# An encoder block on eight cores: FFN input rows 2064 bytes apart instead of 2052, gate segments of 344, 344 and 338 columns instead of 342, 342 and 342

## The chip, the cores and the metric

The kernel runs on all 8 NeuronCores of one Trainium2 chip. The metric is device time in microseconds (us), taken on the slowest core. The median of three timed runs of the kernel before is 1382.93 us (1381.81 to 1383.27).

## The reference, cut to what matters

One layer of a hybrid encoder block, batch 2, 4096 tokens, width 2048, feed-forward width 5632. Each core takes 1024 tokens and a halo.

```
h = rms_norm(x, attn_norm_w)
q, k, v, gate_b, gate_c, u = split(h @ w_in)
attn = banded_attention(q, k, v, sinks)
conv = gate_b * dwconv3(gate_c * u)
x = x + concat(rms_norm(attn), rms_norm(conv)) @ w_out
h = rms_norm(x, ffn_norm_w)
g = dwconv3(h @ w_gate)                 # width-3 convolution along the tokens
x = x + (silu(g) * (h @ w_up)) @ w_down
return rms_norm(x, final_norm_w)
```

The change touches the feed-forward part alone (the last three lines before the return). The gate projection needs the neighbouring tokens too, because of the convolution: 1026 columns (tokens) per core, where the up projection needs 1024.

## The kernel before, in words

Every activation lies in the on-chip memory as channels (128 partitions) by tokens (columns), so tokens are the moving columns of each matmul and the weights are its stationary 128x128 block. All tiles are views of one byte arena with fixed offsets. Five instruction streams, one per engine, are written out by hand and tied together by semaphores; no scheduler decides anything.

The stages in the order of time on TensorE (PE):

- Key and value projections of the input tile `h1T` (rows of 1282 bf16 columns, 2564 bytes apart). The four key matmuls of a step (L518) move 320 or 321 columns of `h1T`, each into another PSUM bank; the value matmuls (L529) move 256 columns of the weights `wkv`, whose rows start at multiples of 16 bytes, two after another into one bank.
- The other input projections (L553): 96 segments of 342 or 343 columns, each 16 matmuls in a row into one bank, one for each 128-channel step `kc`. Attention runs between them.
- The output projection (L608), 16 blocks; for each `kc` three matmuls of 342 columns of `mixT` (rows 2052 bytes apart), each into another bank.
- The feed-forward part, 44 chunks of 128 hidden channels. Chunk c runs `gate(c)`, 48 matmuls (L672): 16 steps `kc`, in each three segments of 342 columns of `h2T` into the banks 4, 5 and 6. Then `up(c)`, 32 matmuls (L692): 16 steps, in each two pieces of 512 columns of `h2T` into banks 0 and 1. `h2T` is a tile of 16 rows, one per `kc`, of 1026 bf16 columns, 2052 bytes apart. After chunks 11, 22 and 33 follows `down` for the eleven chunks before (L712): 352 matmuls of 512 columns of `actb`, whose rows are 1024 columns long (2048 bytes apart), eleven in a row into one bank. The last `down` (L751) is cut into token parts so that the final norm (L723, L728) can follow part by part.

On VectorE (DVE) and ScalarE (ACT) each chunk has a chain: DVE scales the gate sums by the per-token norm `r2bc` out of PSUM into `gbuf` (L1147 for the left halo column, L1148 for the 1026 others through the view `thirds`, which takes the same number of columns from each of three banks); ACT starts the convolution (L921); DVE adds two taps (L1151, L1154); ACT applies silu (L924); DVE scales once more (L1157) and multiplies with the up sums in banks 0 and 1 (L1162), which ends the chunk in `actb`.

What orders PE against that chain: `gate(c)` waits until L1148 of chunk c-1 has emptied the gate banks (`s.f2` at 6(c-1)+2), `up(c)` waits until L1162 of chunk c-1 is through (`s.f2` at 6c), and the last `down` waits at its eleventh matmul for L1162 of the last chunk. Between `gate(0)` and `up(0)` stand three fp32 matmuls (L680) whose column sums give the norm: ACT computes it (L910 to L917), DVE zeroes or keeps its two halo values (L1139), and only then can the chain of chunk 0 begin.

The weights come over GpSimd's DMA queue into six slots (`gub`, L421) and two to four buffers (`wdb`, L429), each load issued when its slot has been read.

Of the kernel before, what the change touches and what calls it, by code (L numbers as in the profile page):

```python
# [5 lines left out]
F32 = mybir.dt.float32  # L6
BF16 = mybir.dt.bfloat16
AF = mybir.ActivationFunctionType
ALU = mybir.AluOpType
# [7 lines left out]
NQ = TOK + 2  # L17
# [10 lines left out]
A0 = 2688  # L28
XRES = A0
H2T = XRES + 65664  # L30
MIXT = H2T + 32832
REST = MIXT + 32832
ARENA = REST + 78476
H1T = A0
# [7 lines left out]
R1BC = RSTDBC + 8208  # L42
assert R1BC + 5136 <= MIXT
KRAW = SQ
# [21 lines left out]
assert SQX + 3 * 2568 <= PBUF  # L66
ACT0 = MIXT
WDB = ACT0 + 45056
GBUF = WDB + 22528
ABUF = GBUF + 4108  # L70
R2BC = ABUF + 4104
SEG = 342
GUB = REST + 49152
assert R2BC + 4104 <= GUB
SM_IDENT = 0
SM_ONES = 256
SM_PAR = 512
# [22 lines left out]
GATE_BANK = 4  # L100
# [62 lines left out]
def gslot(c, k):  # L163
    return (2 * c + k + 3) % 6


class Mem:


    def __init__(self, arena, ps):  # L170
        self.arena = arena
        self.ps = ps
        cv = self.view
        self.ident = cv(SM_IDENT, [128], BF16)
        self.ones = cv(SM_ONES, [128], BF16)
        self.par = cv(SM_PAR, [NPAR], F32)
        self.st = cv(SM_ST, [126], F32)
        self.hf = cv(SM_HF, [2], F32)
        self.onesf = cv(SM_ONESF, [128], F32)
        self.epsT = cv(SM_EPS, [1], F32)  # L180
        self.h1T = cv(H1T, [16, EXT], BF16)
        self.h1flat = cv(H1T, [16 * EXT], BF16)
        self.qT = cv(QT, [8, NQ], BF16)
        self.kT = cv(KT, [2, 1408], BF16)
        self.vtok = cv(VTOK, [11, 256], BF16)
        self.vraw = cv(VRAW, [11, 256], F32)
        self.diag = cv(KRAW, [10, 128], F32)
        self.diag2 = cv(KRAW + 5120, [2], F32)
        self.sq = cv(SQ, [8, NQ], BF16)
        self.rstdbc = cv(RSTDBC, [2, NQ], F32)  # L190
        self.r1bc = cv(R1BC, [1284], F32)
        self.kraw = cv(KRAW, [2, EXT], F32)
        self.xb = [cv(MIXT + 2568 * i, [642], F32) for i in range(NXB)]
        self.mixT = cv(MIXT, [16, NQ], BF16)
        self.wob = cv(WBUF, [8, 16, 128], BF16)
        self.wkv = cv(WBUF, [16, 512], BF16)
        self.u_sb = cv(UBUF, [1029], F32)
        self.cu = cv(CUBUF, [1029], F32)
        self.ycv = cv(YCV, [1026], F32)
        self.r1sq = cv(R1SQ, [1029], F32)  # L200
        self.bias2 = cv(BIAS2, [2, NL], BF16)
        self.q9 = cv(Q9, [2, 8], BF16)
        self.pf = [cv(PBUF, [385], F32), cv(PBUF + 1540, [385], F32)]
        self.sb = [cv(SBUF, [385], F32), cv(SBUF + 1540, [385], F32)]
        self.pn = [cv(PN + 768 * i, [384], BF16) for i in range(4)]
        self.pt = [cv(PT, [3, 128], BF16), cv(PT + 768, [3, 128], BF16)]
        self.biasT = cv(BIAST, [8, 384], BF16)
        self.kmask = cv(KMASK, [260], BF16)
        self.sqc = cv(SQC, [6, NQ], BF16)
        self.acc1 = cv(ACC1, [1408], F32)  # L210
        self.sqx = [cv(SQX + 2568 * i, [642], F32) for i in range(3)]
        self.ln1 = cv(LN1, [1284], F32)
        self.xres = cv(XRES, [16, NQ], F32)
        self.h2T = cv(H2T, [16, NQ], BF16)
        self.sqt = cv(GBUF, [NQ], F32)
        self.acc = cv(ABUF, [NQ], F32)
        self.r2bc = cv(R2BC, [NQ], F32)
        self.actb = [cv(ACT0, [GRP, 1024], BF16), cv(ACT0 + 22528, [GRP, 1024], BF16)]
        self.gub = cv(GUB, [6, 16, 128], BF16)
        self.wdb = [cv(WDB, [GRP, 512], BF16), cv(WDB + 11264, [GRP, 512], BF16), cv(ACT0, [GRP, 512], BF16),  # L220
                    cv(ACT0 + 11264, [GRP, 512], BF16)]
        self.gbuf = cv(GBUF, [NQ + 1], F32)
        self.abuf = cv(ABUF, [1024], F32)
        self.sq3 = [cv(GBUF, [512], F32), cv(GBUF + 2048, [512], F32)]
        self.acc3 = [cv(ABUF, [512], F32), cv(ABUF + 2048, [512], F32)]
        self.r3bc = [cv(R2BC, [512], F32), cv(R2BC + 2048, [512], F32)]
        self.yt = [None, cv(H2T, [16, 256], F32), cv(H2T + 16384, [16, 128], F32), cv(H2T + 24576, [16, 128], F32)]
# [271 lines left out]
def pe_program(e, m, s):  # L499
    ps = m.ps  # L500
# [105 lines left out]
    def out_mm(dc, kc, k):  # L606
        bk = OUT_BANK[dc % 2] + k
        return e.matmul(ps[:, bk * 512:bk * 512 + SEG], lhsT=m.wob[:, (36 + dc) % 8, kc, :],  # L608
                        rhs=m.mixT[:, kc, k * SEG:(k + 1) * SEG], start=(kc == 0), stop=(kc == 15))
# [36 lines left out]
    for kc in range(8, 16):  # L646
        e.wait_ge(s.mixn, kc + 1)
        for dc in range(2):
            for k in range(3):
                ins = out_mm(dc, kc, k)  # L650
            if kc == 15:
                ins.then_inc(s.o_mm, 1)
    for dc in range(2, 16):
        e.wait_ge(s.d_wb[(36 + dc) % 8], 16 * slot_count(36 + dc))
        e.wait_ge(s.o_add, dc - 1)
        for kc in range(16):
            for k in range(3):
                ins = out_mm(dc, kc, k)
        ins.then_inc(s.o_mm, 1)

    def gate(c):
        sl = gslot(c, 0)
        e.wait_ge(s.d_gu[sl], 16 * (c // 3 + 1))
        if c == 0:
            e.wait_ge(s.o_add, 15)
        else:
            e.wait_ge(s.f2, 6 * (c - 1) + 2)
        for kc in range(16):
            if c == 0:
                e.wait_ge(s.h2c, kc + 1)  # L670
            for k in range(3):
                ins = e.matmul(ps[:, (GATE_BANK + k) * 512:(GATE_BANK + k) * 512 + SEG], lhsT=m.gub[:, sl, kc, :],  # L672
                               rhs=m.h2T[:, kc, SEG * k:SEG * (k + 1)], start=(kc == 0), stop=(kc == 15))
        ins.then_inc(s.g_mm, 1)

    def column_sums2():
# [55 lines left out]
    def last_down():  # L732
# [24 lines left out]
        part_sums(len(PARTS) - 1)  # L757

    gate(0)
    column_sums2()  # L760
    up(0)
    for c in range(1, GRP):
        gate(c)
        up(c)
    for gi in range(1, NGRP):
        gate(gi * GRP)
        up(gi * GRP)
        down(gi - 1)
        for cl in range(1, GRP):
            gate(gi * GRP + cl)  # L770
            up(gi * GRP + cl)
# [190 lines left out]
def dve_program(e, m, s):  # L962
    ps, st, par = m.ps, m.st, m.par
# [125 lines left out]
    for x in range(NSEG + 1):  # L1089
# [7 lines left out]
        if x in (12, 24):  # L1097
            g = x // 12 - 1
# [27 lines left out]
    for dc in range(16):  # L1126
# [4 lines left out]
        if dc >= 1:  # L1131
# [2 lines left out]
                e.wait_ge(s.acc2, dc - 1)  # L1134
            e.tensor_tensor(out=m.acc, in0=m.acc, in1=m.sqt, op=ALU.add).then_inc(s.acc2, 1)

    e.wait_ge(s.d_hf, 16)
    e.wait_ge(s.r2, 4)
    e.tensor_tensor(out=m.r2bc[:, 1024:1026], in0=m.r2bc[:, 1024:1026], in1=m.hf, op=ALU.mult).then_inc(s.r2m, 1)  # L1139
    e.wait_ge(s.r2m, 1)  # L1140

    def chunk(c):
        a, g = m.abuf, m.gbuf
        ab, cl = (c // GRP) % 2, c % GRP
        e.wait_ge(s.g_mm, c + 1)
        left = (GATE_BANK + 2) * 512 + SEG - 1
        e.tensor_tensor(out=g[:, 0:1], in0=ps[:, left:left + 1], in1=m.r2bc[:, 1025:1026], op=ALU.mult).then_inc(s.f2, 1)  # L1147
        e.tensor_tensor(out=g[:, 1:1027].rearrange("p (a b) -> p a b", a=3, b=SEG), in0=m.thirds(GATE_BANK, 0, SEG),  # L1148
                        in1=m.r2bc.rearrange("p (a b) -> p a b", a=3, b=SEG), op=ALU.mult).then_inc(s.f2, 1)
        e.wait_ge(s.f1, 2 * c + 1)  # L1150
        e.scalar_tensor_tensor(out=a, in0=g[:, 0:1024], scalar=par[:, P_FW0 + c:P_FW0 + c + 1], in1=a,  # L1151
                               op0=ALU.mult, op1=ALU.add).then_inc(s.f2, 1)
        e.wait_ge(s.f2, 6 * c + 3)
        e.scalar_tensor_tensor(out=a, in0=g[:, 2:1026], scalar=par[:, P_FW2 + c:P_FW2 + c + 1], in1=a,  # L1154
                               op0=ALU.mult, op1=ALU.add).then_inc(s.f2, 1)
        e.wait_ge(s.f1, 2 * c + 2)
        e.tensor_tensor(out=a, in0=a, in1=m.r2bc[:, 0:1024], op=ALU.mult).then_inc(s.f2, 1)  # L1157
        e.wait_ge(s.f2, 6 * c + 5)
        e.wait_ge(s.up_mm, c + 1)
        if c >= 2 * GRP and cl == 0:  # L1160
            e.wait_ge(s.dn_mm, 32 * (c // GRP - 1))
        e.tensor_tensor(out=m.actb[ab][:, cl, :], in0=ps[:, 0:1024], in1=a, op=ALU.mult).then_inc(s.f2, 1)  # L1162
# [46 lines left out]
    for c in range(GRP):  # L1209
        chunk(c)  # L1210
    for gi in range(1, NGRP):
        chunk(gi * GRP)
        add_down(gi - 1)
        for cl in range(1, GRP):
            chunk(gi * GRP + cl)
# [86 lines left out]
```

## Time and profile before

| | kernel before |
|---|---|
| median of 3 timed runs | 1382.93 us (1381.81 to 1383.27) |
| profiled execution, span of its slowest core (core 3) | 1384.9 us |
| spans of the eight cores in it | 1380.2 to 1384.9 us |
| PE busy | 1353.5 us, 98% |
| DVE busy | 646.4 us, 47% |
| ACT busy | 350.9 us, 25% |
| DMA, mean of the 16 engines, by the queues | 41.8% + 6.1% |

The profile gives the span of the profiled execution, from its first to its last instruction, and no device time of that execution beside it; the span is 2.0 us longer than the median of the timed runs. The busy share of PE is counted from the first matmul's start to the modelled end of the last of a group, so it says that matmuls follow each other closely, not how fast they stream: for that, starts are set against starts in the timeline. A row there merges equal instructions; `x48` are 48 of them, the first number is the start of the first, the second the time from there to the end of the last, which is some 0.2 us more than to the start of what follows, as matmuls overlap.

### The profile page before, as it was taken

To read this page: it belongs to the slowest core of one execution; us is meant where nothing else is said; L and a number is where in the kernel's file an instruction comes from. 1 tells how busy PE (TensorE), PEld (TensorE's weight loads), DVE (VectorE), ACT (ScalarE), POOL (GpSimd) and SP (SyncE) were. 2 spreads that over 40 slices of the span, in tenths; PEclk is the share of its full clock that TensorE was granted. 3 is DMA by queue.
4 is the path that set the end of the run, shared out by engine and by line. 5 is a ranking of instruction groups with operands and counts; after the bars stand their busy time and mean duration, and the time that the engine had idled before them with its cause. 6 is when DMAs were issued, how large, how long until landed. Compare 5 with 4: busy or idle time off the path is not lost.

```text
span 1384.9 us, 21891 instructions; the slowest of 8 cores (1380.2 to 1384.9 us)
## 1 busy us (share of the span) xinstructions
PE 1353.5 (98%) x8442; PEld 794.8 (57%) x8442; DVE 646.4 (47%) x984; ACT 350.9 (25%) x666; POOL 200.1 (14%) x262
## 2 busy tenths in 40 slices
PE   5899999999999999999999999999999999999997
PEld 3667767666666555554455554445555445555467
DVE  4656677655333444442234444224454323444346
ACT  4635667632333211110011110001111000111233
POOL 1125445500010000000000000000000000100142
PEclk9999999999999999999999999999999999999999
DMA  9794333346970844442455443426444333951015
GB/s 215 190 164 73 62 62 62 62 65 149 232 120 14 145 77 76 77 77 42 84 91 87 74 74 53 84 50 115 75 76 76 71 65 64 167 97 31 0 39 206
DMA packets 34645, 126.21 MB, mean 91 GB/s; under 512 B 3944, under 2 KB 4208, under 8 KB 32496
## 3 DMA queue, kind: packets, MB, share of 16 engines
q0 software_dynamic: 23504, 97.37, 41.8%
q1 hardware_dynamic: 11040, 27.45, 6.1%
q8 instruction: 69, 1.13, 0.3%
q14 instruction: 32, 0.26, 0.1%
HBM read 213.78 MB, written 8.39 MB: 160 GB/s over the span
## 4 chain that ended last, share of the span: by engine, by line
PE 95%; DMA 2%; DVE 1%; ACT 1%; SPq 0%; issue 0%; ACTq 0%; DVEq 0%; POOLq 0%
PE ps L672 22%; PE ps L692 22%; PE ps L712 16%; PE ps L553 16%; PE ps L608 8%; PE ps L751 5%; DMA arena<-xA 2%; PE ps L529 1%; PE ps L596 1%; PE ps L581 1%; PE ps L518 1%; PE ps L572 1%; DMA arena<-w_kv 1%; PE ps L602 1%; SPq L376 0%
## 5 line engine op out<-in xcount | busy, mean ns | idle before, releaser
L672 PE MATMUL ps<-arena 128*128 128x342 bf16 x2112 | 317.2, 308 | 0.0
L692 PE MATMUL ps<-arena 128*128 128x512 bf16 x1408 | 313.3, 379 | 0.0
L672 PEld LDWEIGHTS ps<-arena 128*128 128x128 bf16 x2112 | 205.9, 97 | 110.3
L553 PE MATMUL ps<-arena 128*128 128x342 bf16 (+1 forms) x1536 | 235.9, 308 | 0.2 <-DMA arena<-w_in 0.2
L692 PEld LDWEIGHTS ps<-arena 128*128 128x128 bf16 x1408 | 137.3, 98 | 163.0 <-issue 0.5
L712 PE MATMUL ps<-arena 128*128 128x512 bf16 x1056 | 228.4, 379 | 0.0
L921 ACT ACTIVATE arena<-arena 128x1024 f32<-128x1024 f32 x44 | 54.6, 1242 | 605.6 <-DVE arena L1148 605.6
L553 PEld LDWEIGHTS ps<-arena 128*128 128x128 bf16 x1536 | 146.2, 97 | 68.9 <-issue 0.6
L712 PEld LDWEIGHTS ps<-arena 128*128 128x128 bf16 x1056 | 103.4, 98 | 124.6
L1171 DVE TENSOR_TENSOR arena<-ps,arena 128x512 f32<-128x512 f32 x96 | 66.4, 692 | 156.5 <-PE ps L712 156.4
L608 PE MATMUL ps<-arena 128*128 128x342 bf16 x768 | 113.9, 308 | 1.5 <-DVE arena L1130 1.0
L1147 DVE TENSOR_TENSOR arena<-ps,arena 128x1 f32<-128x1 f32 x44 | 6.9, 158 | 203.4 <-PE ps L672 203.0
L608 PEld LDWEIGHTS ps<-arena 128*128 128x128 bf16 x768 | 74.3, 97 | 40.8 <-issue 3.4
L442 POOL TENSOR_SCALAR arena<-arena 128x384 bf16<-128x384 f32 (+1 forms) x66 | 81.4, 1234 | 69.4 <-DVE arena L1043 68.7
L1151 DVE SCALAR_TENSOR_TENSOR arena<-arena 128x1024 f32<-128x1024 f32 x44 | 56.6, 1285 | 63.3 <-ACT arena L921 63.3
L1157 DVE TENSOR_TENSOR arena<-arena 128x1024 f32<-128x1024 f32 x44 | 53.9, 1225 | 56.4 <-ACT arena L924 56.4
L751 PE MATMUL ps<-arena 128*128 128x128 bf16 (+2 forms) x704 | 77.7, 272 | 0.4 <-DVE arena L1162 0.4
L924 ACT ACTIVATE arena<-arena 128x1024 f32<-128x1024 f32 x44 | 46.5, 1057 | 123.5 <-DVE arena L1154 123.5
L421 POOL DMA_DIRECT2D arena<-w_gate x44 | 23.3, 529 | 322.2 <-PE ps L672 314.7
L751 PEld LDWEIGHTS ps<-arena 128*128 128x128 bf16 x704 | 54.3, 98 | 24.3 <-issue 1.5
L421 POOL DMA_DIRECT2D arena<-w_up x44 | 23.3, 530 | 264.5 <-PE ps L692 264.5
L1154 DVE SCALAR_TENSOR_TENSOR arena<-arena 128x1024 f32<-128x1024 f32 x44 | 56.5, 1285 | 4.6
(109 smaller groups left out, 1012.0 us busy)
## 6 DMA issues: line engine op xcount, KB each, us to landing
arena<-w_gate POOLq DMA_DIRECT2D x44, 512.0 KB, 5.2
arena<-w_up POOLq DMA_DIRECT2D x44, 512.0 KB, 5.2
arena<-w_down POOLq DMA_DIRECT2D x16, 1408.0 KB, 11.4
arena<-w_in POOLq DMA_DIRECT2D x32, 512.0 KB, 5.8
arena<-xT SPq DMA_DIRECT2D x16, 513.0 KB, 17.9
arena<-w_out POOLq DMA_DIRECT2D x16, 512.0 KB, 6.0
arena<-xB SPq DMA_DIRECT2D x16, 321.0 KB, 15.2
arena<-xA SPq DMA_DIRECT2D x16, 320.0 KB, 16.8
```

What stands on the lines that cost most here:

```text
L442: e.tensor_scalar_mul(out=m.pn[n % 4][0:nq, 0:nk], in0=m.pf[n % 2][0:nq, 0:nk], scalar1=m.st[0:nq, ST_RCP + n % 3:ST_RCP + n % 3 + 1]).the ...
L553: ins = e.matmul(ps[:, bk * 512:bk * 512 + n], lhsT=m.wob[:, (b + 4) % 8, kc, :], rhs=m.h1T[:, kc, c0:c0 + n], start=(kc == 0), stop=(kc = ...
L608: return e.matmul(ps[:, bk * 512:bk * 512 + SEG], lhsT=m.wob[:, (36 + dc) % 8, kc, :], rhs=m.mixT[:, kc, k * SEG:(k + 1) * SEG], start=(kc ...
L672: ins = e.matmul(ps[:, (GATE_BANK + k) * 512:(GATE_BANK + k) * 512 + SEG], lhsT=m.gub[:, sl, kc, :], rhs=m.h2T[:, kc, SEG * k:SEG * (k + 1 ...
L692: ins = e.matmul(ps[:, off:off + w], lhsT=m.gub[:, sl, kc, :], rhs=m.h2T[:, kc, cc:cc + w], start=(kc == 0), stop=(kc == 15))
L712: ins = e.matmul(ps[:, bk * 512:(bk + 1) * 512], lhsT=m.wdb[k % 2][:, kc, f0:f0 + 128], rhs=m.actb[ab][:, kc, half * 512:(half + 1) * 512] ...
L751: ins = e.matmul(ps[:, bk * 512 + q * nt:bk * 512 + (q + 1) * nt], lhsT=m.wdb[b][:, kc, f0:f0 + 128], rhs=m.actb[ab][:, kc, t0:t0 + nt], s ...
L921: e.activation(out=m.abuf, in_=m.gbuf[:, 1:1025], func=AF.Identity, scale=par[:, P_FW1 + c:P_FW1 + c + 1], bias=par[:, P_FB + c:P_FB + c + ...
L1151: e.scalar_tensor_tensor(out=a, in0=g[:, 0:1024], scalar=par[:, P_FW0 + c:P_FW0 + c + 1], in1=a, op0=ALU.mult, op1=ALU.add).then_inc(s.f2, 1)
L1154: e.scalar_tensor_tensor(out=a, in0=g[:, 2:1026], scalar=par[:, P_FW2 + c:P_FW2 + c + 1], in1=a, op0=ALU.mult, op1=ALU.add).then_inc(s.f2, 1)
L1157: e.tensor_tensor(out=a, in0=a, in1=m.r2bc[:, 0:1024], op=ALU.mult).then_inc(s.f2, 1)
L1171: e.tensor_tensor(out=xr, in0=ps[:, bk * 512:(bk + 1) * 512], in1=xr, op=ALU.add).then_inc(s.dn_add, 1)
```

## The change

The tile `h2T` gets rows of 1032 columns (`H2P`), 2064 bytes, of which the first 1026 hold data as before. The gate segments are cut at columns 0, 344 and 688 (`GC` = 344) and are 344, 344 and 338 columns long; the sum stays 1026. The up pieces stay columns 0 to 511 and 512 to 1023. The scaling on DVE takes 344 columns from each of the three gate banks, so 1032 in place of 1026; the last six of bank 6 are not written by these matmuls, their factors in `r2bc` are set to zero once, and the results go to columns of `gbuf` that nothing reads. The left halo column is now the 338th of bank 6. Behind `h2T` all offsets move up by 192 bytes, behind `gbuf` by 28 more.

```diff
-MIXT = H2T + 32832
+MIXT = H2T + 33024
...
-ABUF = GBUF + 4108
+ABUF = GBUF + 4136
...
+GC = 344
+H2P = 1032
+assert R2BC + 4 * H2P <= GUB
...
-        self.h2T = cv(H2T, [16, NQ], BF16)
+        self.h2T = cv(H2T, [16, H2P], BF16)
...
-        self.r2bc = cv(R2BC, [NQ], F32)
+        self.r2bc = cv(R2BC, [H2P], F32)
...
-        self.gbuf = cv(GBUF, [NQ + 1], F32)
+        self.gbuf = cv(GBUF, [H2P + 1], F32)
...
             for k in range(3):
-                ins = e.matmul(ps[:, (GATE_BANK + k) * 512:(GATE_BANK + k) * 512 + SEG], lhsT=m.gub[:, sl, kc, :],
-                               rhs=m.h2T[:, kc, SEG * k:SEG * (k + 1)], start=(kc == 0), stop=(kc == 15))
+                c0, n = GC * k, min(GC, NQ - GC * k)
+                ins = e.matmul(ps[:, (GATE_BANK + k) * 512:(GATE_BANK + k) * 512 + n], lhsT=m.gub[:, sl, kc, :],
+                               rhs=m.h2T[:, kc, c0:c0 + n], start=(kc == 0), stop=(kc == 15))
...
+    e.memset(m.r2bc[:, NQ:H2P], 0.0).then_inc(s.r2m, 1)
     e.wait_ge(s.d_hf, 16)
     e.wait_ge(s.r2, 4)
     e.tensor_tensor(out=m.r2bc[:, 1024:1026], in0=m.r2bc[:, 1024:1026], in1=m.hf, op=ALU.mult).then_inc(s.r2m, 1)
-    e.wait_ge(s.r2m, 1)
+    e.wait_ge(s.r2m, 2)
...
-        left = (GATE_BANK + 2) * 512 + SEG - 1
+        left = (GATE_BANK + 2) * 512 + NQ - 1 - 2 * GC
...
-        e.tensor_tensor(out=g[:, 1:1027].rearrange("p (a b) -> p a b", a=3, b=SEG), in0=m.thirds(GATE_BANK, 0, SEG),
-                        in1=m.r2bc.rearrange("p (a b) -> p a b", a=3, b=SEG), op=ALU.mult).then_inc(s.f2, 1)
+        e.tensor_tensor(out=g[:, 1:1 + H2P].rearrange("p (a b) -> p a b", a=3, b=GC), in0=m.thirds(GATE_BANK, 0, GC),
+                        in1=m.r2bc.rearrange("p (a b) -> p a b", a=3, b=GC), op=ALU.mult).then_inc(s.f2, 1)
```

No engine's instructions change their order; PE, ACT, GpSimd and the DMA queues issue as many as before. The one added instruction is DVE's memset, between the end of the output projection and the first chunk. On DVE there, before (a name says line, operation, tiles and shape):

```order
L1130 TENSOR_TENSOR arena<-ps,arena 128x1026
L1135 TENSOR_TENSOR arena<-arena 128x1026
L1139 TENSOR_TENSOR arena<-arena 128x2
L1147 TENSOR_TENSOR arena<-ps,arena 128x1
L1148 TENSOR_TENSOR arena<-ps,arena 128x1026
L1151 SCALAR_TENSOR_TENSOR arena<-arena 128x1024
```

and after, where the lines have moved by three or four:

```order
L1133 TENSOR_TENSOR arena<-ps,arena 128x1026
L1138 TENSOR_TENSOR arena<-arena 128x1026
L1140 MEMSET arena 128x6
L1143 TENSOR_TENSOR arena<-arena 128x2
L1151 TENSOR_TENSOR arena<-ps,arena 128x1
L1152 TENSOR_TENSOR arena<-ps,arena 128x1032
L1155 SCALAR_TENSOR_TENSOR arena<-arena 128x1024
```

The memset stands ahead of the instruction that waits for the norm; the scaling of a chunk has grown from 1026 to 1032 columns.

## Rows read from the trace of the kernel before

**Rows 1.** The page, its head, the clock line and the chain that ended last.

```profile
span 1384.9 us, 21891 instructions; the slowest of 8 cores (1380.2 to 1384.9 us)
...
PEclk9999999999999999999999999999999999999999
...
PE 95%; DMA 2%; DVE 1%; ACT 1%; SPq 0%; issue 0%; ACTq 0%; DVEq 0%; POOLq 0%
PE ps L672 22%; PE ps L692 22%; PE ps L712 16%; PE ps L553 16%; PE ps L608 8%; PE ps L751 5%; DMA arena<-xA 2%; PE ps L529 1%; PE ps L596 1%; PE ps L581 1%; PE ps L518 1%; PE ps L572 1%; DMA arena<-w_kv 1%; PE ps L602 1%; SPq L376 0%
```

**Rows 2.** The page's groups: busy us, mean ns, idle before.

```profile
L672 PE MATMUL ps<-arena 128*128 128x342 bf16 x2112 | 317.2, 308 | 0.0
L692 PE MATMUL ps<-arena 128*128 128x512 bf16 x1408 | 313.3, 379 | 0.0
```

**Rows 3.** Windows, the feed-forward chunks: us, busy of each engine, PEclk, DMA share, GB/s.

```profile
447.90:1294.00 846.10, 846.10 (x4585) 447.67 (x4583) 344.32 (x361) 107.14 (x96) 51.73 (x98) 1.00 0.46 79
```

**Rows 4.** Timeline of PE, a down and the chunks behind it: start us, us, what.

```profile
617.94 76.14 PE L712 MATMUL ps<-arena 128*128 128x512 bf16 x352
693.91 7.21 PE L672 MATMUL ps<-arena 128*128 128x342 bf16 x48
700.97 7.12 PE L692 MATMUL ps<-arena 128*128 128x512 bf16 x32
...
791.96 7.21 PE L672 MATMUL ps<-arena 128*128 128x342 bf16 x48
```

**Rows 5.** Timeline of PE, the last part of the last down, matmuls of 128 columns.

```profile
1358.55 9.99 PE L751 MATMUL ps<-arena 128*128 128x128 bf16 x176
1368.38 1.11 PE L723 MATMUL ps<-arena 128*128 128x128 f32 x8
```

**Rows 6.** Timeline of PE in the key and value stage.

```profile
62.41 0.82 PE L529 MATMUL ps<-arena 128*128 128x256 bf16 x6
63.06 0.72 PE L518 MATMUL ps<-arena 128*128 128x321 bf16 x4
63.61 0.82 PE L529 MATMUL ps<-arena 128*128 128x256 bf16 x6
```

**Rows 7.** Timeline of PE, one segment of the input projections.

```profile
102.76 2.49 PE L553 MATMUL ps<-arena 128*128 128x342 bf16 x16
105.08 0.33 PE L572 MATMUL ps<-arena 128*128 128x384 bf16 x1
```

**Rows 8.** Timeline of PE, two instants inside the up of rows 4.

```profile
701.61 0.38 PE L692 MATMUL ps<-arena 128*128 128x512 bf16 x1
...
702.49 0.38 PE L692 MATMUL ps<-arena 128*128 128x512 bf16 x1
```

**Rows 9.** Timeline of PE, the first two chunks.

```profile
455.08 1.90 PE L680 MATMUL ps<-arena 128*128 128x342 f32 x6
456.82 7.12 PE L692 MATMUL ps<-arena 128*128 128x512 bf16 x32
463.78 7.21 PE L672 MATMUL ps<-arena 128*128 128x342 bf16 x48
470.92 7.12 PE L692 MATMUL ps<-arena 128*128 128x512 bf16 x32
```

**Rows 10.** Timeline of DVE and ACT, the chain of chunk 0.

```profile
459.69 0.16 DVE L1139 TENSOR_TENSOR arena<-arena 128x2 f32<-128x2 f32 x1 [7.55 <-ACT arena L917]
...
469.55 1.23 DVE L1162 TENSOR_TENSOR arena<-ps,arena 128x1024 bf16<-128x1024 f32 x1 [0.17 <-DVE arena L1157]
```

**Rows 11.** Timeline of DVE, a chunk in the middle.

```profile
701.31 1.22 DVE L1148 TENSOR_TENSOR arena<-ps,arena 128x1026 f32<-128x1026 f32 x1
...
709.29 1.23 DVE L1162 TENSOR_TENSOR arena<-ps,arena 128x1024 bf16<-128x1024 f32 x1 [0.17 <-DVE arena L1157]
```

**Rows 12.** Timeline, the end of the last chunk.

```profile
1294.08 2.32 PE L751 MATMUL ps<-arena 128*128 128x512 bf16 x10
1295.44 1.22 DVE L1162 TENSOR_TENSOR arena<-ps,arena 128x1024 bf16<-128x1024 f32 x1 [0.17 <-DVE arena L1157]
1296.81 3.40 PE L751 MATMUL ps<-arena 128*128 128x512 bf16 x15 [0.42 <-DVE arena L1162]
```

More of the change, by code:

```diff
@@ L73 @@
 GUB = REST + 49152
-assert R2BC + 4104 <= GUB
+GC = 344
+H2P = 1032
+assert R2BC + 4 * H2P <= GUB
 SM_IDENT = 0
```

## The prediction, made blind

> **What bounds the kernel now.** I read the page first: the chain that ended last is 95% PE, and the gate and up matmuls of the feed-forward part (L672, L692) hold 22% of the span each, with no idle time before them [rows 1, 2]. In the chunks the windows show PE busy for all of 846.1 us at granted clock 1.00 [rows 3], the upper of its two levels, 2.4 GHz, so a column takes 0.4167 ns. No wait is there to be removed: only the pace of the matmuls can change, so I turned to the timeline and set starts against starts.
>
> One chunk is a gate and an up. Seven of them go from 693.91 to 791.96: 98.05 us, 14.007 us each; the gate takes 7.05 us of it (7.06 in the one shown), the up the other 6.96 [rows 4]. Per matmul:
>
> - gate: 7.05/48 = 146.9 ns, where 342 columns are 142.5 ns: 4.4 ns over its columns;
> - up: 6.96/32 = 217.5 ns, where 512 columns are 213.3 ns: 4.2 ns over;
> - down: (693.91 - 617.94)/352 = 215.8 ns for 512 columns: 2.5 ns over [rows 4];
> - last down: (1368.38 - 1358.55)/176 = 55.9 ns for 128 columns, 53.3 ns: 2.5 ns over [rows 5].
>
> Down differs from gate and up in where its moving rows start. Rows of `actb` are 2048 bytes apart and begin at multiples of 16. Rows of `h2T` are 2052 bytes apart and a gate segment is 684 bytes, so each start's remainder modulo 16 is 4 lower than the one before: a quarter of the matmuls start at a multiple of 16. The same holds for a quarter of the up matmuls (row steps of 4).
>
> There is a second difference: gate and up change the PSUM bank at each matmul, down stays in one for eleven. The key and value stage tells these apart. There L529 moves `wkv` rows that begin at multiples of 16 and changes bank at every second matmul: (63.06 - 62.41)/6 = 108.3 ns, (63.61 - 63.06)/4 = 137.5 ns for L518, which moves misaligned rows of `h1T` [rows 6]. Over their columns (106.7 and 133.75 ns) that is 1.7 and 3.8 ns, to about 2 ns because the timeline gives starts to 0.01 us. Weak, but on the side of alignment. Inside the up itself, bank changed each time: the first three steps, whose matmuls start at 700.97 and 701.61, two of them leading from an aligned row, take 0.64/3 = 213 ns; the next four, up to 702.49, 0.88/4 = 220 ns [rows 4, 8]. That one I take as deciding: same banks, same engine, other remainders.
>
> One row speaks for a finer rule. L553's 16 matmuls of 342 columns, also misaligned three times in four, take (105.08 - 102.76)/16 = 145.0 ns, 2.5 over [rows 7]. There the remainder rises by 4 from row to row. So the loss lies less in a misaligned start than in how one start follows the last. For the change this is the same: all starts become remainder 0, as in down.
>
> **The change part by part.**
>
> *Gate rows.* Row step 2064 = 129 x 16 and segment 688 = 43 x 16, so all 48 starts are multiples of 16. The columns stay 1026 per step. The trace has no 344- or 338-column matmul; nearest are the aligned rows of 512 and 128 columns, both 2.5 ns over [rows 4, 5]. Per step 2 x (143.3 + 2.5) + (140.8 + 2.5) = 435.0 ns, times 16 = 6.960 us, against 7.05: 0.09 us less. Bounds: nothing over the columns (16 x 427.5 = 6.84 us), and what they pay now (7.05 us). I take 2.5, since two sizes in long runs agree on it.
>
> *Up rows.* 32 x 215.8 = 6.907 us against 6.96: 0.05 us less. Bounds: 32 x 213.3 = 6.83 and 6.96.
>
> A rule that speaks against both: the Trainium skill (TensorE: Matmul & The Clock Gate, Back-to-back issue gap) puts the gap of warm matmuls at N/2.4 + 2.5 ns whatever the start of the row. By it the gate step is 435.0 ns now as well, and nothing could be gained; the gate's 146.9 and the up's 217.5 disagree with it, down's 215.8 agrees. Another page of the Trainium skill (SBUF — State Buffer, its note on 16-byte cachelines) has a penalty for each line crossed. A segment of 684 bytes touches 43.5 lines on average now and 43 then, an up row 64.75 and 64; at the price of eight columns a line that would be 24 x 3.33 ns = 0.08 us in each, 7.0 us over 44 chunks. L553 touches as many lines as the gate and pays 2.5 ns [rows 7], so I don't use it.
>
> *Sum in the stream.* Chunk after: 6.960 + 6.907 = 13.867 us; 14.007 - 13.867 = 0.140 us. Times 44: 6.16 us.
>
> *What is given back.* Two places are not bound by the stream. (1) Chunk 1: its gate starts at 463.78 and its up at 470.92, 7.14 us where 7.05 is usual: up(1) waits about 0.09 us for the chain of chunk 0, whose L1162 ends at 470.78 [rows 9, 10]. That chain begins behind the column sums (L680, 455.08) and doesn't shrink, so what up(0) and gate(1) save, 0.14 us, goes into that wait. (2) The last down waits at its eleventh matmul for the last L1162, idle 0.42 us [rows 12]; that chain starts at the end of the last gate, so the 0.05 us of the last up are given back. Both chains grow by the six columns of L1148: 1.22 us/1026 x 6 = 7 ns each [rows 11]. Together 0.21 us. Left: 5.95, say 6.0 us.
>
> *DVE's memset.* 128x6, issued while DVE sits idle for 7.55 us until L917 [rows 10]: nothing. Without that cover it would be about the 0.16 us of the 128x2 instruction there.
>
> *The wider L1148.* 7 ns in a chain with slack: L1162 ends at 710.52 and the next up starts after 714.5, as two stages of 7 us follow the gate's end at 700.97 (714.97); 4.4 us to spare now, 4.3 after [rows 4, 11]. Gate(c+1), at 707.93 or later, waits for L1148's end, 702.53. The shifted offsets of `acc`, `r2bc` and of what lies behind `h2T` touch operations that are in this slack or keep their remainder modulo 16; nothing, at most some tens of ns in the tail. Weight loads have no wait before PE in the chunks [rows 2]; they get 0.14 us less per chunk.
>
> Total: 1384.9 - 6.0 = 1378.9 us in the profiled execution. Its span stands 2.0 us above the median of the runs shown, so the forecast is 1382.93 - 6.0 = 1376.9 us.
>
> **The rivals.**
>
> A. *The surplus is not alignment but the changing bank* (or whatever else goes with it). For: gate, up and L518 all change banks and all pay about 4 ns; down and L553 stay and pay 2.5. Against: rows 8, and L529. Then the stream keeps its pace: 1382.9 us. This is also the case in which the change does not do what it says.
>
> B. *Aligned matmuls pay less than 2.5.* For: the 213 ns of rows 8, which is nothing over the columns. Against: those three matmuls follow slower ones and may catch up; long aligned runs show 2.5. At half the price, 1.25 ns x 80 x 44 = 4.4 us more: 1372.5 us. At no price at all 1368.
>
> C. *Only part comes.* The 338-column segment ends inside a 16-byte line: if it costs like 344, 2.5 ns x 16 x 44 = 1.8 us are lost, 1378.7 us. If only the gate gains, 43 x 0.09 = 3.9 us: 1379.0; if only the up gains, 42 x 0.05 = 2.2 us: 1380.7.
>
> D. *The other side: the chain of a chunk becomes the bound.* L1148 reads three banks at 344 columns and writes `gbuf` under new offsets; up(c+1) waits for L1162. The chain from gate's end to L1162's end is 710.52 - 700.97 = 9.55 us and has 4.3 us to spare. Beyond that each chunk pays: at a growth of 4.5 us, 41 x 0.2 = 8.2 us less the 6.0 gained, 1385.1 us; it decides from about 4.45 us. For: DVE and ACT addresses do change. Against: it needs every step of the chain almost half again as slow.
>
> **How the numbers follow.** Forecast 0.72 (its own range 1375.0 to 1378.3: three runs before spread by 1.5 us, and the price may be off by 0.3 ns a matmul, 1 us), A 0.05, B 0.10, C 0.10 (0.02 of it up alone), D 0.03. The range runs from 1373.8, which takes in part of B, to 1379.8, which takes in most of C; left out are A, D, up alone and about half of B, under 0.2. What a measurement can tell from no change is about 0.2%, 2.8 us: faster below 1380.2, slower above 1385.7. Faster: forecast, B, C without up alone: 0.90. Same: A, up alone and the mild part of D: 0.08. Slower: 0.02.
>
> **What would show it.** Right: gate groups 6.96 us from start to the up's start, up groups 6.91, 13.87 per chunk; down unchanged at 215.8 ns; gate(1) to up(1) still about 7.14 us, now with idle time before up(1) of about 0.2; idle before the last L1162's waiter 0.47 instead of 0.42. A: 7.05 and 6.96 stay. B: gate below 6.93. C: 338-column steps at the pace of the 344 ones, or one of the two stages unchanged. D: PE idle before L692 behind L1162 in most chunks. The prediction is wrong if the chunks move by more than 0.03 us from 13.87, or if they do as said and the total doesn't follow.

## The result: 5 to 6 us faster, as forecast, for another reason than the one given

| | before | after |
|---|---|---|
| first timing, median | 1382.93 us | 1378.29 us |
| ratio, 95% interval | | 0.9963 (0.995 to 0.9976) |
| timed again with more runs, median | 1382.86 us | 1377.07 us |
| ratio, 95% interval | | 0.9958 (0.9946 to 0.9971) |
| profiled execution, span of the slowest core | 1384.9 us | 1375.4 us |
| PE busy, 98% of the span in both | 1353.5 us | 1347.5 us |

The forecast was 1376.9 us, between 1373.8 and 1379.8. The medians lie inside, the second one, 5.8 us below before, nearest to it. Executions in which the cores of one die ran long at a lower clock (up to 1645 us) count in these medians and not in the ratios; without them the two pairs are 1382.69 and 1377.67 us, 1382.86 and 1376.97 us.

The page of the changed kernel, its head, clock and the costliest groups (busy us, mean ns, idle before); they answer to [rows 1, 2]:

```profile
span 1375.4 us, 21892 instructions; the slowest of 8 cores (1374.4 to 1375.4 us)
...
PEclk9999999999999999999999999999999999999999
...
PE 94%; DMA 2%; DVE 1%; ACT 1%; issue 0%; SPq 0%; DVEq 0%; ACTq 0%
...
L675 PE MATMUL ps<-arena 128*128 128x344 bf16 (+1 forms) x2112 | 313.4, 308 | 0.0
L695 PE MATMUL ps<-arena 128*128 128x512 bf16 x1408 | 311.1, 379 | 0.2 <-DVE arena L1166 0.2
```

Count and mean duration are what they were; only the busy time of the groups has shrunk, by 3.8 and 2.2 us. The mean of one (308 and 379 ns) includes a tail that overlaps the next matmul and hides the pace. The timeline of PE shows it (start us, time to the last end, what), a down and the chunks behind it, to be set beside [rows 4]:

```profile
612.83 76.14 PE L715 MATMUL ps<-arena 128*128 128x512 bf16 x352
688.80 7.12 PE L675 MATMUL ps<-arena 128*128 128x344 bf16 x48
695.76 7.07 PE L695 MATMUL ps<-arena 128*128 128x512 bf16 x32
...
785.87 7.12 PE L675 MATMUL ps<-arena 128*128 128x344 bf16 x48
```

The gate takes 695.76 - 688.80 = 6.96 us (forecast 6.960), seven chunks 97.07 us, 13.867 each (forecast 13.867, before 14.007), the down 75.97 us as before. From the first gate to the last down's restart the stream took 1296.81 - 448.04 = 848.77 us before [rows 9, 12] and 1287.28 - 444.30 = 842.98 us after (the first gate starts at 444.30): 5.79 us less, where the prediction's own terms gave 5.95. The granted clock of the seven chunks is 1.00 in both kernels.

The profiled spans differ by 9.5 us. The other 3.7 us were gained before the first gate, in code that the change leaves alone: PE began the input projections at 66.08 us before and at 62.33 after, since the key and value matmuls ahead of them waited 21.2 us in all there (19.0 of it for `w_kv`) and 17.3 here (14.1). On the eight cores of the execution before, that start lies between 61.15 and 66.08 us. So this is how one core and one execution differ from another, and not shown to be the change, and a reader who took the difference of two spans for the gain would have it wrong by more than half.

### The profile page after: what moved, and what is told of

It reads as the page before. It is cut to its first block, busy times and chain, and to the rows that moved or that the text cites. A ratio compares the mean times of both kernels' runs of the same rounds, so it can differ in the third digit from the quotient of the medians.

```text
span 1375.4 us, 21892 instructions; the slowest of 8 cores (1374.4 to 1375.4 us)
## 1 busy us (share of the span) xinstructions
PE 1347.5 (98%) x8442; PEld 796.1 (58%) x8442; DVE 646.8 (47%) x985; ACT 351.3 (26%) x666; POOL 200.7 (15%) x262
## 4 chain that ended last, share of the span: by engine, by line
PE 94%; DMA 2%; DVE 1%; ACT 1%; issue 0%; SPq 0%; DVEq 0%; ACTq 0%
PE ps L675 22%; PE ps L695 21%; PE ps L715 17%; PE ps L555 16%; PE ps L610 8%; PE ps L754 5%; DMA arena<-xA 2%; PE ps L531 1%; PE ps L598 1%; PE ps L583 1%; PE ps L574 1%; PE ps L520 1%; PE ps L604 1%; ACT arena L957 0%; PE ps L726 0%
## 5 line engine op out<-in xcount | busy, mean ns | idle before, releaser
L675 PE MATMUL ps<-arena 128*128 128x344 bf16 (+1 forms) x2112 | 313.4, 308 | 0.0
L610 PE MATMUL ps<-arena 128*128 128x342 bf16 x768 | 113.9, 308 | 1.5 <-DVE arena L1133 1.0
L1151 DVE TENSOR_TENSOR arena<-ps,arena 128x1 f32<-128x1 f32 x44 | 7.0, 159 | 197.1 <-PE ps L675 196.9
```

## Experiments

Each row of numbers below is read off the timeline of the slowest core: seven chunks after the first down (in the two kernels that keep the bank, one chunk later), from one gate's start to the seventh's after it. Read in the same way on all eight cores, the time of a chunk repeats within 0.002 us in every kernel. Where a trace lacks the record of the first up matmul (`x31`), gate and up are told by the chunk as a whole. A time called single is that of one execution beside one of before, good to a microsecond or so.

### Does a misaligned start cost, and under which condition?

The prediction had left this open: the input projections (L553) pay nothing though three of four starts are misaligned [rows 7]. Three orders of the same 48 gate matmuls, on the layout of the kernel before, make a table of two by two with it: bank kept or changed, remainder rising or falling.

```diff
-        for kc in range(16):
-            if c == 0:
+        steps = [(kc, k) for k in range(3) for kc in range(16)]
+        if c == 0:
+            steps = [(kc, k) for kc in range(16) for k in range(3)]
+        first, last = steps[0][0], steps[-1][0]
+        for kc, k in steps:
...
-            for k in range(3):
...
```

That is bank kept, remainder rising. The other two have another first line of `steps`: bank kept and falling, then bank changed and rising:

```diff
+        steps = [(kc, k) for k in range(3) for kc in reversed(range(16))]
...
+        steps = [(kc, k) for kc in reversed(range(16)) for k in reversed(range(3))]
```

> The kernel before, but gate(c) for c>=1 runs segment by segment: 16 matmuls in a row into one bank, then the next bank. The starts of the moving rows have the same remainders modulo 16 as before (a quarter of them 0), but the remainder rises by 4 from one matmul to the next and the bank is kept. Three theories of the surplus that the change removed (7.05 us for a gate before, 6.96 after). S, each misaligned start costs by itself: 7.05 us stays. B, a misaligned start costs only where the PSUM bank changes: about 6.97 us, the 145.2 ns of the input projections times 48. T, it costs only where the remainder falls from one row to the next: about 6.97 us.

> As the one before it, but the 16 steps of a segment run from the last to the first, so the bank is kept and the remainder falls by 4 each time. S: gate 7.05 us. B: 6.97 us. T: 7.05 us.

> The kernel before with the 48 matmuls of a gate (c>=1) in exactly reversed order: the bank changes at every matmul as before, the remainder rises by 4 each time. S: gate 7.05 us. B: 7.05 us. T: 6.97 us.

Timeline of PE, bank kept and remainder rising (the up of these kernels is that of before, 6.96 us):

```profile
701.79 7.13 PE L675 MATMUL ps<-arena 128*128 128x342 bf16 x48
...
799.27 7.13 PE L675 MATMUL ps<-arena 128*128 128x342 bf16 x48
```

Bank kept, remainder falling:

```profile
702.48 7.12 PE L675 MATMUL ps<-arena 128*128 128x342 bf16 x48
709.44 7.12 PE L695 MATMUL ps<-arena 128*128 128x512 bf16 x32
...
799.92 7.12 PE L675 MATMUL ps<-arena 128*128 128x342 bf16 x48
```

Bank changed, remainder rising:

```profile
690.64 7.13 PE L675 MATMUL ps<-arena 128*128 128x342 bf16 x48
...
788.13 7.13 PE L675 MATMUL ps<-arena 128*128 128x342 bf16 x48
```

Chunks of 97.48/7 = 13.926, 97.44/7 = 13.920 and 97.49/7 = 13.927 us. Less the up's 6.96 the gate is 6.97, 6.96 and 6.97 us in all three. S falls with the first, B with the third, T with the second. None of the three theories survives, and a misaligned start by itself costs next to nothing: 145.0 to 145.2 ns a matmul, 2.5 to 2.7 over the 342 columns, with three misaligned starts in four. Single times: 1378.4, 1378.8 and 1380.3 us beside 1383.1.

A fourth kernel is the changed one with all rows moved to remainder 8; what lies behind each of the two tiles moves up by 16 bytes:

```diff
-MIXT = H2T + 33024
+MIXT = H2T + 33024 + 16
...
-WDB = ACT0 + 45056
+WDB = ACT0 + 45056 + 16
...
-        self.h2T = cv(H2T, [16, H2P], BF16)
+        self.h2T = cv(H2T + 8, [16, H2P], BF16)
...
-        self.actb = [cv(ACT0, [GRP, 1024], BF16), cv(ACT0 + 22528, [GRP, 1024], BF16)]
+        self.actb = [cv(ACT0 + 8, [GRP, 1024], BF16), cv(ACT0 + 22528 + 8, [GRP, 1024], BF16)]
```

> The changed kernel with the tiles h2T and actb moved up by 8 bytes: every moving row of gate, up and down starts at remainder 8, never another one. Everything else of the change is in. Price of a misaligned start from before and after: 0.09 us over 36 misaligned gate matmuls, 2.5 ns; 0.05 us over 24 in the up, 2.1 ns. S: gate 6.96 + 48 x 2.5 ns = 7.08 us, up 6.907 + 32 x 2.1 = 6.97 us, down 75.97 + 352 x 2.2 ns = 76.75 us. B: gate 7.08, up 6.97, down 75.97 (its bank is kept). T: all at the aligned pace, gate 6.96, up 6.907, down 75.97.

```profile
614.68 76.13 PE L715 MATMUL ps<-arena 128*128 128x512 bf16 x345
690.65 4.55 PE L675 MATMUL ps<-arena 128*128 128x344 bf16 x30
...
788.47 7.19 PE L675 MATMUL ps<-arena 128*128 128x344 bf16 x48
```

The down takes 75.97 us, no dearer than aligned; a chunk takes 97.82/7 = 13.974 us, 0.107 above the aligned one, where S and B said 0.18 and T nothing. All three miss again, by the size as well. Single time: 1381.8 us beside 1383.1.

What the four have in common is something else: where one matmul's row ends and the next begins. Before, the segments of a gate join without a gap, and so do the rows of `h2T` (1026 columns, 2052 bytes). Unless the joint falls on a multiple of 16 bytes, the next row begins in the very 16-byte line in which the last one ended: 36 of 48 times in a gate, and in the up 12 times between the two pieces and 8 times over the 4-byte gap to the next row. Down never meets this, nor does L553, nor any of the three orders. With remainder 8 the three gate segments of a step join twice inside a line, the up pieces once, 48 times a chunk. Theory L: such a joint costs. Averaged over the 32 to 34 gates and as many ups that a trace holds whole, a gate takes 7.048 us before and 6.960 after, an up 6.958 and 6.906, so of the 0.140 us of a chunk 0.088 is the gate's and 0.052 the up's. The price is 0.088 us/36 = 2.4 ns from the gate and 0.052/20 = 2.6 ns from the up; 48 x 2.4 ns = 0.115 us against the 0.107 just measured.

### Aligned, but in the same line

```diff
-                c0, n = GC * k, min(GC, NQ - GC * k)
+                c0, n = 336 * k, min(GC, NQ - GC * k)
...
-                ins = e.matmul(ps[:, off:off + w], lhsT=m.gub[:, sl, kc, :], rhs=m.h2T[:, kc, cc:cc + w],
+                ins = e.matmul(ps[:, off:off + w], lhsT=m.gub[:, sl, kc, :], rhs=m.h2T[:, kc, cc - cc // 64:cc - cc // 64 + w],
```

> The changed kernel, but the second and third gate segment and the second up piece begin 8 columns (16 bytes) earlier, at columns 336, 672 and 504, lengths unchanged: the products of these pieces are taken of shifted columns, so the output is not the reference's. Every start is still a multiple of 16 bytes, but 2 of 3 gate rows and 1 of 2 up rows begin in the very 16-byte line in which the row before ended. Theory L, formed on the runs before: what costs is a row that begins in the line in which the previous matmul's row ended, 0.088 us / 36 = 2.4 ns each. L: gate 6.96 + 32 x 2.4 ns = 7.04 us, up 6.907 + 16 x 2.4 ns = 6.945 us. Theory S (misaligned starts cost): gate 6.96, up 6.907 us.

```profile
691.01 7.20 PE L675 MATMUL ps<-arena 128*128 128x344 bf16 x48
...
788.78 7.19 PE L675 MATMUL ps<-arena 128*128 128x344 bf16 x48
```

97.77/7 = 13.967 us a chunk: 0.100 above the changed kernel, where L said 0.115 and alignment said nothing. Every start is a multiple of 16 here, and 48 joints pay 2.1 ns each. PSUM banks, lengths and the number of instructions are those of the changed kernel. Single time: 1382.5 us beside 1382.9. Alignment is thus not needed for the cost, as the three orders show that its absence is not enough.

### Misaligned, but never in the same line

The layout and segments of before, in another order of the pieces:

```diff
-            for k in range(3):
+            for k in (0, 2, 1):
...
-            for (cc, w, off) in rg:
+            for (cc, w, off) in reversed(rg):
```

> The kernel before with its layout and segments (2052 bytes, 342 columns, three starts in four misaligned), in another order alone: gate segments 0, 2, 1 and up pieces 1, 0 within each step. The bank still changes at each matmul. No row begins in the line where the one before ended. L: gate 48 x 145.1 = 6.965 us, up 6.907 us, time as the changed kernel's, 1377 to 1378 us. S: gate 7.05, up 6.96, time 1382.9 us. Theory of the changing bank: as S.

```profile
689.82 7.13 PE L672 MATMUL ps<-arena 128*128 128x342 bf16 x48
696.78 7.07 PE L692 MATMUL ps<-arena 128*128 128x512 bf16 x32
703.69 7.12 PE L672 MATMUL ps<-arena 128*128 128x342 bf16 x48
...
786.93 7.12 PE L672 MATMUL ps<-arena 128*128 128x342 bf16 x48
```

Gate 6.96 us, up 6.91, 97.11/7 = 13.873 us a chunk, 0.134 of the 0.140 us that the change gains. Ratio to before 0.9958 (0.9945 to 0.9971), the same as that of the changed kernel, timed beside it:

> The changed kernel timed again beside the others. Its chunk stream is shorter by 0.14 us x 44 less 0.2, 6.0 us: ratio 0.9957. The first timing gave 0.9963 (0.995 to 0.9976).

Measured 0.9958 (0.9946 to 0.9971). Two exchanged loops, with no byte of the layout moved and no DVE work added, give what the change gives but for 0.006 us a chunk, and a time that cannot be told from it. This settles that the gain is not alignment as such: in this kernel alignment is one way to keep joints out of a line.

### Half of the change at a time

Rows 2064 bytes apart with 342-column segments:

```diff
-MIXT = H2T + 32832
+MIXT = H2T + 33024
...
-        self.h2T = cv(H2T, [16, NQ], BF16)
+        self.h2T = cv(H2T, [16, 1032], BF16)
```

> Half of the change: rows of h2T 2064 bytes apart, gate segments still 342 columns, on DVE nothing changed. L: in each step two of three boundaries fall inside a line (bytes 684 and 1368), the row's end at byte 2052 does not: gate 6.96 + 32 x 2.4 ns = 7.04 us; up no shared line, 6.907 us. S: 32 misaligned starts, 7.04 us, and the up aligned, 6.907 us. Both: the up's half of the gain and a tenth of the gate's.

```profile
691.10 7.20 PE L672 MATMUL ps<-arena 128*128 128x342 bf16 x48
...
788.73 7.20 PE L672 MATMUL ps<-arena 128*128 128x342 bf16 x48
```

97.63/7 = 13.947 us, the 7.04 + 6.907 expected to the third digit. And the changed kernel with its rows put back to 2052 bytes:

```diff
-        self.h2T = cv(H2T, [16, H2P], BF16)
+        self.h2T = cv(H2T, [16, NQ], BF16)
```

> The other half: gate segments of 344, 344 and 338 columns, DVE's 1032 columns and the memset, but rows of h2T 2052 bytes apart. L: rows join as before and three of four starts share their line with the end before: 24 boundaries inside the steps and 12 between them, gate 6.96 + 36 x 2.4 ns = 7.05 us; up as before, 6.96 us. S: 36 misaligned starts, 7.05 and 6.96 us. Both: nothing gained, time 1382.9 us.

```profile
690.84 7.22 PE L675 MATMUL ps<-arena 128*128 128x344 bf16 x48
...
788.91 7.21 PE L675 MATMUL ps<-arena 128*128 128x344 bf16 x48
```

98.07/7 = 14.010 us: nothing gained. The stride alone brings 0.060 of the 0.140 us a chunk, the segments alone nothing, both together all. Single times: 1381.9 and 1384.0 us beside 1384.2.

### How far back does it reach?

The aligned kernel with shared lines again, with pieces that begin two lines and eight lines before the end of the one before (`328 * k` and `cc // 32`; `280 * k` and `cc // 8`):

> As the kernel with the aligned overlap, but the pieces begin 16 columns (32 bytes) earlier than where the piece before ended, so in the 16-byte line before the last one it read; the output is not the reference's. If only the very last line counts (L in its narrow form): gate 6.96 us, up 6.907 us. If any overlap with the row before costs: gate 7.04, up 6.945 us. S: 6.96 and 6.907 us.

> The changed kernel with the second and third gate segment and the second up piece beginning 64 columns (eight 16-byte lines) before the end of the piece before them; products of shifted columns, so the output is not the reference's. An overlap of one line cost 13.967 us a chunk, of two lines 13.919 us, where the changed kernel has 13.867. If only lines read just before cost, this one has 13.867 us a chunk; if any line of the row before costs when read again, 13.92 us or more.

Two lines back:

```profile
690.14 7.16 PE L675 MATMUL ps<-arena 128*128 128x344 bf16 x48
...
787.57 7.16 PE L675 MATMUL ps<-arena 128*128 128x344 bf16 x48
```

Eight lines back:

```profile
689.73 7.12 PE L675 MATMUL ps<-arena 128*128 128x344 bf16 x48
...
786.79 7.12 PE L675 MATMUL ps<-arena 128*128 128x344 bf16 x48
```

13.919 us with two lines, half the surcharge of one line (13.967), and 13.866 with eight, none. Single times: 1380.3 us beside 1384.2, and 1377.4 beside 1383.0. L in its narrow form (the very last line alone) misses the middle case, which came out between its two expectations. What fits all runs is that it costs to read a line again that was read just before. What in the memory or in the read path takes the time, and how it fades between two and eight lines, was not separated and stays open.

### Where else it holds

The output projection joins its segments of `mixT` in the same way. On top of the changed kernel, its two loops over `kc` take the order 0, 2, 1:

```diff
-            for k in range(3):
+            for k in (0, 2, 1):
                 ins = out_mm(dc, kc, k)
```

> The changed kernel, and in the output projection, whose rows of mixT are still 2052 bytes apart with segments of 342, the segments go in the order 0, 2, 1. L: its matmuls go from 147.7 to 145.2 ns, 2.4 x 0.75 x 2 of 3 boundaries at least, 720 matmuls x about 2 ns = 1.3 us less than the changed kernel. S: nothing, same time as the changed kernel.

Timeline of PE in this kernel, the first matmuls of the output projection, its last 444 and the first gate:

```profile
326.71 3.65 PE L610 MATMUL ps<-arena 128*128 128x342 bf16 x24
...
379.73 64.57 PE L610 MATMUL ps<-arena 128*128 128x342 bf16 x444
444.14 1.03 PE L675 MATMUL ps<-arena 128*128 128x344 bf16 x6
```

and in the changed kernel:

```profile
325.70 3.65 PE L610 MATMUL ps<-arena 128*128 128x342 bf16 x24
...
398.79 45.67 PE L610 MATMUL ps<-arena 128*128 128x342 bf16 x310
444.30 1.90 PE L675 MATMUL ps<-arena 128*128 128x344 bf16 x12
```

64.41/444 = 145.1 ns against 45.51/310 = 146.8. The expectation had 147.7 for the latter; 36 joints in 48 at 2.4 ns, as in the gate, give the 146.8 measured. From its first matmul to the first gate the stage takes 444.14 - 326.71 = 117.43 us here and 444.30 - 325.70 = 118.60 in the changed kernel, 1.17 us less (1.3 expected). The second trace of the changed kernel has 118.60 too, and seven cores of this one have 117.42 or 117.43. Median 1376.33 us, ratio to before 0.9949 (0.9936 to 0.9962). Its interval and that of the changed kernel overlap, so the times alone don't show the last microsecond; the stage does. It has the lowest median measured here.

## Why the prediction was right in its number and wrong in its cause

**What bounds the kernel: right.** No wait was there to be removed, and the gain is the pace of gate and up, 44 x 0.140 = 6.16 us, less what two waits give back.

**The price per matmul: right in size.** 2.5 ns over the columns, taken from long runs of 512 and 128 columns, held for 344, 338 and 512: 6.96 and 6.91 us. What made the number good was to trust long homogeneous runs over the 213 ns of three matmuls in a mixed stream; rival B, built on those, would have been 4.4 us off. Nor did the 338-column segment cost like 344 (rival C): a step of 435.0 ns has no room for it.

**The cause: wrong.** The step that failed is "that one I take as deciding: same banks, same engine, other remainders" [rows 4, 8]. Inside the up, the steps with other remainders were also the ones whose rows meet inside a line: by L the first three steps hold no such joint or one and the next four hold four, 0.65 and 0.87 us, against the 0.64 and 0.88 read there. So that row could not tell the two apart. Alignment happened to go with the gain in gate, up and down; the one row against it, L553 [rows 7], was explained away as the remainder rising instead of falling. The prediction's own up rows speak against that already, as their remainder rises by 4 from row to row too and they pay 4.2 ns; the run with bank kept and remainder falling refuted it: 6.96 us. Rival A, the changing bank, did not come either: with a new bank at every matmul the reversed gate took 6.97 us. What the runs showed in place of alignment is the joint inside a 16-byte line, 2.1 to 2.6 ns each. That the change removes this cause too, by aligning every start, is luck: the number came out, the reason did not. Had it offered padding to the input projections, the same reasoning without that row would have promised a gain where there is none.

**The rule that spoke against it.** The Trainium skill (TensorE: Matmul & The Clock Gate, Back-to-back issue gap) has N/2.4 + 2.5 ns for a warm matmul. The runs agree with it to 0.2 ns wherever no line is shared, aligned or not: 145.0 to 145.2 at 342 columns, 215.8 at 512. That section of the Trainium skill calls this the isolated gap and puts a sustained stream at about 131 ns for 512 columns; here 352 in a row took 215.8 ns each, so the measurement decides for the formula in a stream too. The other rule of the Trainium skill (SBUF — State Buffer, its note on 16-byte cachelines) prices each crossing into a new line; here a segment of 342 columns crosses as many lines in the cheap orders as in the dear one, and it is coming back to the same line that cost 2.4 ns. Its line of 16 bytes fits: joints at remainder 0 (the changed kernel) cost nothing, and those at 8 do. As 688 bytes is an odd number of 16s, half of the free joints lie in the middle of 32 bytes, so a line of 32 does not fit.

**What is given back: found, but too small.** The two places were right. Where the last down waits for the last L1166, the idle time is 0.48 us (forecast 0.47):

```profile
1284.48 2.32 PE L754 MATMUL ps<-arena 128*128 128x512 bf16 x10
...
1287.28 10.95 PE L754 MATMUL ps<-arena 128*128 128x512 bf16 x50 [0.48 <-DVE arena L1166]
```

For the other, gate(1) to up(1), the prediction said "still about 7.14 us". There it forgot that the 0.05 us saved by up(0) ahead of it also ends in that wait, though its sum counts it: 7.20. It is 467.26 - 459.89 = 7.37 us, so 0.37 us in all are given back (6.16 - 5.79) where the sum had 0.21. That the idle time shown, 0.24 us, is near the forecast 0.2 is an accident, as the profile counts it from the modelled end of gate(1), at 7.12 us. The 0.16 us that are missing stand against the step "DVE's memset: nothing": the chain of chunk 0 has grown. Timeline, changed kernel:

```profile
448.35 0.06 DVE L1140 MEMSET arena<- 128x6 f32 x1
...
451.26 1.89 PE L683 MATMUL ps<-arena 128*128 128x342 f32 x6
...
455.57 0.19 ACT L920 ACTIVATE arena<-arena 128x1 f32<-128x1 f32 x1
...
456.21 0.16 DVE L1143 TENSOR_TENSOR arena<-arena 128x2 f32<-128x2 f32 x1 [7.79 <-ACT arena L920]
456.54 0.16 DVE L1151 TENSOR_TENSOR arena<-ps,arena 128x1 f32<-128x1 f32 x1 [0.17 <-DVE arena L1143]
...
465.89 1.23 DVE L1166 TENSOR_TENSOR arena<-ps,arena 128x1024 bf16<-128x1024 f32 x1 [0.17 <-DVE arena L1161]
467.26 4.04 PE L695 MATMUL ps<-arena 128*128 128x512 bf16 x18 [0.24 <-DVE arena L1166]
```

and before, beside [rows 10]:

```profile
459.40 0.19 ACT L917 ACTIVATE arena<-arena 128x1 f32<-128x1 f32 x1
...
460.22 0.16 DVE L1147 TENSOR_TENSOR arena<-ps,arena 128x1 f32<-128x1 f32 x1 [0.37 <-DVE arena L1139]
```

ACT ends at 455.76 and DVE starts at 456.21, 0.45 us later, where it was 0.10 before. Of these 0.35 us the next step gives 0.20 back: L1151 waits 0.17 us behind L1143, where the same instruction waited 0.37 before. From the start of the column sums to the end of L1166 it is 465.89 + 1.23 - 451.26 = 15.86 us, against 470.78 - 455.08 = 15.70 before [rows 9, 10]; that is 0.16 us, of which 0.007 is the wider scaling. All eight cores show it in the eight kernels that have the memset (15.85 to 15.89 us), none in the six without it (15.68 to 15.73). Those eight also share the second count of `r2m` that DVE waits for, the 1032 columns and the new offsets, so it is not shown that the memset is what does it, nor how.

**The wider L1148 and the slack: right.** Its mean went from 1216 to 1224 ns with 1032 columns, and no other chunk shows PE waiting for L1166. Rival D did not come.

## What to carry to other kernels

Set starts against starts in the timeline and compare each stage with columns/2.4 GHz + 2.5 ns; a surplus of 1 to 2 ns a matmul with no idle time is worth looking for where thousands are in line. If consecutive matmuls move pieces that join end to end, make the joints fall on multiples of 16 bytes, or, for nothing, issue the pieces so that neighbours do not follow each other. And where a row contradicts the explanation, as L553 did, it is the explanation that is to be tested, even when the number comes out.

## What was not expected of the hardware

- A matmul whose moving row begins in the 16-byte line in which the previous one's row ended took 2.1 to 2.6 ns longer, aligned or not; two lines back about 1.1 ns (0.052 us over 48 joints), eight lines back nothing.
- A misaligned start costs 0.2 ns at most by itself: 145.0 to 145.2 ns for 342 columns with three of four misaligned, 215.8 for 512 columns, as many as aligned, all at remainder 8.
- In the kernels that have a memset of 0.06 us on DVE, done 8 us earlier, the instruction behind it started 0.45 us after the ACT instruction that it waited for, instead of 0.10, and the chain was 0.16 us longer. Which part of the edit does this was not tested.
